# Every second MLP weight unit asked for from GpSimd's queue instead of SP's

**Profile.** How to read it: one execution, slowest core, us unless ns; L and a number is a source line. 1 busy time by engine, 2 the same in 40 slices (tenths; PEclk the granted TensorE clock), 3 DMA queues, 4 the chain that set the end, 5 groups by cost and what they waited for, 6 DMA issues and landing times.

```text
span 842.5 us, 7063 instructions; the slowest of 8 cores (835.3 to 842.5 us)
## 1 busy us (share of the span) xinstructions
PE 674.7 (80%) x2552; PEld 412.1 (49%) x2552; DVE 560.2 (66%) x469; ACT 320.1 (38%) x335; POOL 5.0 (1%) x18
## 2 busy tenths in 40 slices
PE   4979976997798999697777768657778788887876
PEld 1643333386657784132455545334455554454453
DVE  3677766676377683417778776776666866666675
ACT  2441011041311210004274446345556665556563
POOL 1000000000000000000000000000000000000000
PEclk9859988898998999999698898898999999999999
DMA  8999999999999999999999999999999999999996
GB/s 268 337 342 347 332 333 343 341 341 321 340 338 341 335 336 344 334 336 338 338 340 338 334 339 335 336 336 328 341 337 338 339 340 338 336 339 336 335 334 235
DMA packets 39096, 280.53 MB, mean 333 GB/s; under 512 B 4371, under 2 KB 4499, under 8 KB 5142
## 3 DMA queue, kind: packets, MB, share of 16 engines
q1 hardware_dynamic: 38752, 279.72, 98.5%
q10 hardware_dynamic: 310, 0.36, 0.1%
HBM read 279.54 MB, written 0.52 MB: 332 GB/s over the span
## 4 chain that ended last, share of the span: by engine, by line
DMA 70%; PE 16%; DVE 8%; ACT 3%; issue 2%; SPq 0%; ACTq 0%; DVEq 0%
DMA raw<-w_ada 24%; DMA raw<-w_dn 21%; DMA raw<-w_up 17%; DVE acc L659 5%; PE ps L1093 4%; DMA raw<-w_uk 2%; DMA raw<-w_wo 2%; PE ps L949 2%; DVE split L839 2%; PE ps L975 2%; ACT split L524 1%; PE ps L937 1%; DMA raw<-w_uv 1%; PE ps L1146 1%; DMA work_q<-pos 1%
## 5 line engine op out<-in xcount | busy, mean ns | idle before, releaser
L839 DVE TENSOR_TENSOR split<-raw,split 128x2048 fp32r<-128x2048 f32 x111 | 253.8, 2292 | 116.4 <-ACT split L524 116.2
L524 ACT ACTIVATE split<-raw 128x2048 fp32r<-128x2048 f32 x111 | 211.7, 1912 | 166.0 <-DMA raw<-w_up 96.6
L659 DVE SCALAR_TENSOR_TENSOR acc<-raw,csil,acc 128x1024 f32<-128x1024 f32 x169 | 217.0, 1284 | 63.6 <-DMA raw<-w_ada 57.6
L1146 PE MATMUL ps<-split,h_parts 128*128 128x512 f32 x192 | 90.1, 469 | 61.5 <-DVE split L839 58.5
L1146 PE MATMUL ps<-split,small 128*128 128x512 f32 x256 | 105.2, 411 | 41.3 <-DVE split L839 41.0
L1147 PE MATMUL ps<-split,small 128*128 128x512 f32 x256 | 100.2, 391 | 0.0
L1146 PEld LDWEIGHTS ps<-split,h_parts 128*128 128x128 f32 x192 | 42.3, 221 | 93.2 <-issue 51.9
L1147 PE MATMUL ps<-split,h_parts 128*128 128x512 f32 x192 | 84.9, 442 | 0.0
L1146 PEld LDWEIGHTS ps<-split,small 128*128 128x128 f32 x256 | 48.0, 187 | 68.7 <-issue 60.2
L975 PE MATMUL ps<-raw,feat 128*128 128x512 f32 x128 | 65.3, 657 | 0.0
L1164 PE MATMUL ps<-raw,feat 128*64 128x512 f32 x128 | 58.4, 598 | 0.0
(11 more groups left out here) (176 smaller groups left out, 549.8 us busy)
## 6 DMA issues: line engine op xcount, KB each, us to landing
raw<-w_ada SPq DMA_DIRECT2D x95, 1024.0 KB, 9.8
raw<-w_up SPq DMA_DIRECT2D x64, 1024.0 KB, 9.3
raw<-w_dn SPq DMA_DIRECT2D x64, 1024.0 KB, 9.2
raw<-w_wo SPq DMA_DIRECT2D x16, 1024.0 KB, 9.1
raw<-w_uq SPq DMA_DIRECT2D x6, 1024.0 KB, 8.8
feat<-xt SPq DMA_DIRECT2D x4, 1024.0 KB, 12.2
raw<-w_cq SPq DMA_DIRECT2D x4, 1024.0 KB, 32.9
raw<-w_ckv SPq DMA_DIRECT2D x4, 1024.0 KB, 33.0
```

The costliest lines, as they stand in the source:

```text
L524: A(parts_of(x)[0], src, ACT.Copy).then_inc(hi_done, 1)
L659: op_ = V.scalar_tensor_tensor(out=to, in0=src[:, k], scalar=csil[:, 0, row:row + 1], in1=to, op0=ALU.mult, op1=ALU.add)
L839: V.tensor_tensor(low, src, high.bitcast(F32), ALU.subtract).then_inc(lo_done, 1)
L1146: M(o, st, low[:, cols], start=first, stop=False)
```

**Timings so far.**

- times of three runs: 850.81, 852.72, 855.51 us
- median: 852.72 us
- span of the profiled execution, slowest core: 842.5 us
- spans of the 8 cores: 835.3 to 842.5 us
- busy share of PE, DVE, ACT, POOL: 80%, 66%, 38%, 1%
- moved by DMA, mean rate: 280.53 MB, 333 GB/s

**Reference program.**

```python
def sublayer(x, c_act, w_ada, b_ada, g_pre, g_post, fn):
    shift, scale, gate = jnp.split(c_act @ w_ada + b_ada, 3, axis=-1)
    h = rmsnorm(x, g_pre) * (1 + scale[:, None, :]) + shift[:, None, :]
    return x + gate[:, None, :] * rmsnorm(fn(h), g_post)

def squared_relu_mlp(h, w_up, w_down):
    return jnp.square(jax.nn.relu(h @ w_up)) @ w_down

# x = sublayer(x, ..., mla_mixer)          attention
# x = sublayer(x, ..., squared_relu_mlp)   MLP
```

**Patch.** From the first `up` unit to the last unit before `dn` chunk 14 (places 119 to 250 of the order), the units at odd places are asked for by GpSimd, on semaphores `pool_full` of their own, and those at even places by SP as before. That is 66 units: 32 `up`, 28 `dn`, 6 `w_ada`. Both engines keep the same two waits for each unit (u-14 read, u-3 landed). The last 12 units (`dn` chunks 14 and 15 and four of `w_ada`) are again SP's. The wait counts follow how many units of each kind a slot has had.

```diff
+    pool_full = {s: sem(f"pool_full{s}") for s in range(1, RAW, 2)}
...
+    def by_pool(u):
+
+        return AT["up", 0] <= u < AT["dn", 4 * CHUNKS - 8] and u % 2 == 1
+
+    def landed(u):
+
+        return pool_full[u % RAW] if by_pool(u) else raw_full[u % RAW]
+
     def filled(eng, x):
 
         u = AT[x]
-        eng.wait_ge(raw_full[u % RAW], 16 * (u // RAW + 1))
+        eng.wait_ge(landed(u), 16 * (sum(by_pool(v) == by_pool(u) for v in range(u % RAW, u, RAW)) + 1))
         return raw[:, u % RAW, :]
...
+    def ask(eng, u, x):
+
+        if u >= RAW:
+            read(eng, ORDER[u - RAW])
+        if u >= AT["uq", 0]:
+            filled(eng, ORDER[u - FLYING])
+        src = units[x[0]][x[1]]
+        if x != HALVED:
+            eng.dma_start(raw[:, u % RAW, 0:src.shape[1]], src).then_inc(landed(u), 16)
+        else:
+            for k in (0, 1):
+                half = slice(1024 * k, 1024 * k + 1024)
+                eng.dma_start(raw[:, u % RAW, half], src[:, half]).then_inc(half_full[k], 16)
+
     @block.sync
...
         for u, x in enumerate(ORDER):
-            if u >= RAW:
-                read(sp, ORDER[u - RAW])
-            if u >= AT["uq", 0]:
-                filled(sp, ORDER[u - FLYING])
-            src = units[x[0]][x[1]]
-            if x != HALVED:
-                sp.dma_start(raw[:, u % RAW, 0:src.shape[1]], src).then_inc(raw_full[u % RAW], 16)
-            else:
-                for k in (0, 1):
-                    half = slice(1024 * k, 1024 * k + 1024)
-                    sp.dma_start(raw[:, u % RAW, half], src[:, half]).then_inc(half_full[k], 16)
+            if by_pool(u):
+                continue
+            ask(sp, u, x)
...
+        for u, x in enumerate(ORDER):
+            if by_pool(u):
+                ask(pool, u, x)
 
         pool.wait_ge(gate_out, 8)
```

**Effect.** Change in run time: +1.5%.

The kernel took 865.28 us (median; 863.12 to 866.84) against 854.12 us for the kernel before (a fourth run of 855.68 us has joined its three): 1.0149 times as long, with a 95% interval of 1.0123 to 1.0175. That is slower, by 11.2 us, and above the range that was forecast.

A forecast was written before the change was run, and what follows sets the result against it. The prediction took the weight stream over DMA to bound the kernel where the change acts, with no bytes removed or added. It summed 852.7 + 1 = 853.7 us, range 847 to 864 us, and forecast no change that can be told.

The forecast's parts named there:

- the stream of weights sets the pace in the MLP: In the MLP, weight DMA was to set the pace: DMA share 1.00 at 336 to 339 GB/s.
- a second issuer relieves nothing: SP waits for landings, 171.6 us over 64 `up` units or 2.7 us each, not for issuing, so another issuer gains nothing.
- two units would move side by side: In the changed range two queues feed the engines in turn, so two units move at the same time.
- they would land nearly in pairs: In the changed range, units sharing the engines from two queues would land nearly two at a time; no size given.
- The step that failed: A late issue by GpSimd is covered if it takes less than the one to two units still queued, 3 to 6 us.
- The term of 0.05 us for each of the 66 units: Each unit asked for by GpSimd might lose or gain 0.05 us, which would be 3 us in all.
- The sum of the prediction: Whole kernel: 852.7 + 1 = 853.7 us, no change that can be told; chance of same 0.55.
- The way to a slower time that the prediction named: Units 119 to 250: GpSimd's descriptors slow the stream 3% over some 410 us, 853 + 12 = 865 us; slower 0.29.
- The opposite way that the prediction named: Two queues overlap better, 347 GB/s against 338, 2.6% of 410 us, giving 842 us; faster 0.16.

**Why the prediction was wrong.**

The main cause: the limit of three units on their way, which was enough for one queue, is too little once two queues share it. With the change the kernel took 865.28 us against 854.12 us, 1.0149 times as long as before. With the limit raised to four units in the same range it took 1.0041 times as long (1.0020 to 1.0062), and with five 1.0038 (1.0019 to 1.0058), each against the kernel before on the same chip, while four units in the kernel with one queue changed nothing that can be told (0.9975, 0.9946 to 1.0004).

Point by point:

- That the stream of weights sets the pace in the MLP was right. Between the two profiled executions the range of the change became 14.1 us longer (405.9 to 420.0 us from the landing of its first unit to that of unit 250), of which an estimated 11 us are due to the change, as the execution before was 0.8% quicker already ahead of the range. The rate there was 309 to 333 GB/s on the slowest core, in place of 336 to 339 GB/s. No request of GpSimd's ended more than 1.55 us after the landing it needed, so nothing behind the stream held it up.
- That a second issuer relieves nothing was right: SP's issue takes 0.33 us of the 3.1 us that a unit takes in the stream. The Trainium skill, in "Perfetto Trace Analysis", section "DMA Optimizations", says that spreading DMAs over several issuing engines may help if generating descriptors is the bottleneck. Here it was not: the trace shows engines that were 98.5% taken by one queue already.
- That two units would move side by side was right, that they would land nearly in pairs only in part. The standard deviation of the time between landings rose from 0.37 to 1.26 us, but with the change only 6% of the landings came within 1.5 us of the one before. By the Trainium skill, "DMA: Bandwidth & Descriptors", section "SWDGE vs HWDGE vs iDMA", a DMA engine takes the queues that feed it in turn. The trace agrees so far as both queues do work at once: for 27% of the time each had at least four packets at work.
- The step that failed is the next one: that one to two units, 3 to 6 us of work, would still be queued whenever a new one is asked for. This was counted as if units landed evenly. They did not, and the data asked for but not begun fell to 0.52 to 0.84 MB at its 1st percentile on the cores, from 1.00 to 1.34 MB. At 338 GB/s that is 1.5 to 2.5 us of work, where one unit is 3.1 us. Fewer than 14 packets were at work on the 16 engines for 2.1% of the time in place of 0.8%. Over the runs with three units on their way the loss goes with this rest (mean of the cores): 0.67 MB with the change (1.0149 times as long), 0.71 MB with 43 units alternating with GpSimd's queue (1.0112), 0.80 MB with the 43 alternating with ScalarE's (1.0062), 0.89 MB with 66 units in blocks of 11 (1.0017) and 1.10 MB with all 132 on GpSimd's queue (1.0013). Before it was 1.09 MB, and with two queues and four units 1.03 MB.
- The term of 0.05 us for each of the 66 units was therefore mis-sized: by the times it was 11.2 / 66 = 0.17 us. The sum of the prediction took 1 us for all of it, a figure for which it gave no reason.
- The way to a slower time that the prediction named, 865 us, had the right size by luck, for a reason that did not hold: GpSimd's orders to the DMA engines (descriptors) coming late or costing time between packets. With all 132 units of the range on GpSimd's queue the kernel took 1.0013 times as long (0.9992 to 1.0034), so that queue alone costs nothing that can be told, though its requests came as late as with the change (median 1.18 us). With 43 units asked for from ScalarE and none from GpSimd it took 1.0062 times as long (1.0021 to 1.0102), so two queues lose without GpSimd.
- GpSimd's later request may still add to it. Its requests ended 1.18 us after the landing that released them, SP's 0.39 us, and the same 43 units asked for from GpSimd took 1.0112 times as long (1.0073 to 1.0151). The intervals of these two runs overlap, so this is not settled.
- A second queue as such is not the cause: 66 units on GpSimd's queue in blocks of 11, so that both queues were at work for 8% of the time only, took 1.0017 times as long (0.9996 to 1.0038).
- The opposite way that the prediction named, two queues that reach 347 GB/s, did not come about: with the change the best stretch of 80 us on the cores looked at had 341 GB/s, on the one core that kept its pace.

What stays open: the 0.4% that neither four nor five units gave back, and how a thin supply lengthens the packets. That the small rest of data asked for is what costs the time is argued from these runs, which all changed more than that alone; that a higher limit gives most of the time back is shown. On one chip the mean 8 KB packet between 540 and 805 us took 389 ns with one queue and four units, 392 ns with one GpSimd queue, 394 ns with two queues and four units, and 400 ns with 43 units alternating between two queues at three. Idle engines explain little of that: with the change 15.89 packets were at work on average, before it 15.97, which is 0.5%, while the mean packet took 398 ns in place of 385 ns, or 3% more, of which about 1% is the difference of the two executions.

**What to carry to other kernels.**

A limit on transfers in flight that was found with one queue need not carry over to two: here the landings became uneven, and the data still queued at the worst moments fell from 1.09 to 0.67 MB. Before a stream is split over queues, look whether issuing takes the time at all (here 0.33 us of 3.1), and if it is split, raise the limit or hand over in long blocks (here 1.0041 and 1.0017, so neither gained anything over one queue). Before taking a size from two profiles, compare them also ahead of the change: here they differed by 0.8% there. Here a DMA share of 0.98 to 1.00 did not show that the stream had slowed; read the GB/s beside it and the time between landings.

**What the runs showed of the hardware that was not expected.**

- GpSimd's queue was as fast as SP's, within the noise, for 1 MB units when it fed the engines alone: 1.0013 times the time (0.9992 to 1.0034) with 138 MB over it, and its requests took 0.53 us each against 0.33 us on SP.
- From the landing that released it to the end of a request it took GpSimd 1.18 us, SP 0.39 us and ScalarE 0.41 us (medians).
- With two queues and three units on their way the cores spread over 20.2 us in the profiled execution (844.8 to 865.0 us) and over 10.2 to 14.0 us in the three others; before, the profiled one spread over 7.2 us (835.3 to 842.5 us), and 19 executions in a later round over 6.3 us (median).
